# Stacking the state-space input over four phase pairs in a transformer layer kernel

## What was changed

u is projected in phase order (the moving operand is read with a stride of 8), copied to a staging buffer laid out by phase pairs (`ust` for strips 0 to 3, `u2` for the others), and from there 16 small transfers per strip on SyncE's queue stack four phase pairs of each group of 32 channels on 128 rows (`Vp`, `Vo`). The states and the history then take two matmuls of 128 rows instead of eight of 32. The history is worked off in 16 pieces of two strips each instead of 8 of four, and starts within strip 3. ssm_out splits the odd lags. The output bias is added to xr by GpSimd instead of by a matmul in `mix`. Cmod is filled by GpSimd instead of ScalarE, Bm by VectorE instead of GpSimd. ScalarE waits for the previous stacking before it overwrites the staging buffer. The scratch of the software DMA queue is set to 8192.

```diff
-    nc = bass.Bass("TRN2", target_bir_lowering=False)
+    nc = bass.Bass("TRN2", target_bir_lowering=False, dynamic_dma_scratch_size=8192)
...
+                def stack_u(s):
+
+                    wait_acc_free(sp, ("proj", s, 3))
+                    if s > NPREV:
+                        sp.wait_ge(s_mm, s - NPREV)
+                    src = u2[s % 2][:] if is_out(s) else ust
+                    for jj in range(4):
+                        for q in range(4):
+                            sp.dma_start(out=stacked(s)[(3 - q) * 32:(4 - q) * 32, jj],
+                                         in_=src[jj * 32:(jj + 1) * 32, q]).then_inc(v_in, 16)
...
-                                ins = pe.matmul(bank[:, 0:W], lhsT=w_inb[:, kt, c0:c0 + 128], rhs=tT[:, kt, 0:W],
+                                ins = pe.matmul(bank[:, 0:W].rearrange("p (r n) -> p r n", r=T),
+                                                lhsT=w_inb[:, kt, c0:c0 + 128], rhs=by_phase(tT[:, kt, 0:W]),
                                                 start=st, stop=sp_)
...
-                        for n in range(4):
-                            wait_acc_free(pe, ("proj", s, n))
+                        pe.wait_ge(v_in, 256 * (s + 1))
...
-                            for r in range(T):
-                                for jj in range(4):
-                                    ins = pe.matmul(BIG[:, jj, col:col + nch],
-                                                    lhsT=Wst[jj * 32:(jj + 1) * 32, ct, T - 1 - r, comp, :],
-                                                    rhs=uc[jj * 32:(jj + 1) * 32, :, r], start=r == 0, stop=r == T - 1,
-                                                    tile_position=(jj * 32, 0), skip_group_check=True)
+                            for jj in range(4):
+                                for h in range(2):
+                                    ins = pe.matmul(BIG[:, jj, col:col + nch], lhsT=Wst[:, 4 * ct + jj, comp, 1 - h, :],
+                                                    rhs=stacked(s)[:, jj, ct, h * nch:(h + 1) * nch], start=h == 0, stop=h == 1,
+                                                    skip_group_check=True)
...
+                    if h % 8 == 0:
+                        pe.wait_ge(v_in, 256 * (2 * ph + 2))
...
-                        for r in range(T):
-                            for jj in (2 * pair, 2 * pair + 1):
-                                ins = pe.matmul(BIG[:, jj, col:col + NPREV * NC],
...
+                        for jj in (2 * pair, 2 * pair + 1):
+                            for b in range(2):
+                                ins = pe.matmul(
+                                    BIG[:, jj, comp * 2 * NC:(comp + 1) * 2 * NC].rearrange("p (q n) -> p q n", q=2),
+                                    lhsT=Wst[:, 4 * ct + jj, comp, 1 - b, :], rhs=Vp[:, 2 * ph:2 * ph + 2, jj, ct, b * NC:(b + 1) * NC],
+                                    start=b == 0, stop=b == 1, skip_group_check=True)
...
-                        pe.matmul(out, lhsT=ones2[:], rhs=b0hl[:, h * 512:(h + 1) * 512], start=False,
-                                  stop=True).then_inc(acc_mm, 1)
...
-                proj(3, range(6))
+                for n in range(4):
+                    proj(3, (n,))
+                    if n > 0:
+                        history(n - 1)
+                proj(3, (4, 5))
+                history(3)
                 transposes("x", 4, (0, 1))
-                history(0)
+                history(4)
...
-                proj(4, (4, 5))
-                history(7)
-                proj(4, range(6, 10))
+                for n in range(4, 8):
+                    proj(4, (n,))
+                    history(8 + n)
+                proj(4, (8, 9))
                 states_turning(4, 5)
...
+                    if n == 0:
+                        if 0 < s < NPREV:
+                            act.wait_ge(v_in, 256 * s)
+                        elif s > NPREV + 1:
+                            act.wait_ge(v_in, 256 * (s - 1))
                     wait_acc_written(act, ("proj", s, n))
...
-                        pl.tensor_tensor(out=xr[r % 4][:], in0=xr[r % 4][:], in1=G0a[:], op=ALU.mult).then_inc(xr_g, 1)
+                        pl.tensor_tensor(out=xr[r % 4][:], in0=xr[r % 4][:], in1=G0a[:], op=ALU.mult).then_inc(xr_m, 1)
+                        pl.wait_ge(xr_m, r + 1)
+                        pl.tensor_tensor(out=xr[r % 4][:], in0=xr[r % 4][:], in1=ustB0[:], op=ALU.add).then_inc(xr_g, 1)
```

More of the change, by code:

```diff
@@ L1 @@
+import itertools
 import math
@@ L230, in _front @@
         G0a = sb("G0a", [128, D], F32)
-        b0hl = sb("b0hl", [64, D], BF16)
-        ones2 = sb("ones2", [64, 128], BF16)
+        zer = sb("zer", [64, 128], BF16)
+        ustB0 = sb("ustB0", [128, D], F32)
+        ust = ustB0[:].bitcast(BF16).rearrange("p (q c n) -> p q c n", q=4, c=4)
+        Vo = sb("Vo", [128, 4, 4, 2 * NC], BF16)
         cosT = sb("cosT", [128, 16, NC + 1], F32)
@@ L307, in _front @@
         w_glub = sb("w_glub", [128, 4, 512], BF16)
-        u2 = [sb("u%d" % i, [128, 4, 512], BF16) for i in range(2)]
+        u2 = [sb("u%d" % i, [128, 4, 4, 2 * NC], BF16) for i in range(2)]
         Hb = sb("Hb", [128, 16, 2, NC], BF16)
@@ L397, in proj_move @@
             if g[0] == "u":
-                return (u2[s % 2][:, g[1], 0:W] if is_out(s) else uprev[:, g[1], s * 512:(s + 1) * 512]), bank[:, 0:W]
+                return ((u2[s % 2][:] if is_out(s) else ust)[:, :, g[1], 0:W // 4],
+                        bank[:, 0:W].rearrange("p (q n) -> p q n", q=4))
             if g[0] == "q":
@@ L411, in proj_move, with stacked, by_phase @@
             return vt[:, c0, :, 0:64], bank[:, 0:128].rearrange("p (a b) -> p a b", b=64)
-        def chunks(ap):
-            return ap.rearrange("p (c r) -> p c r", r=T)
+        def stacked(s):
+            return Vo[:] if is_out(s) else Vp[:, s]
+        def by_phase(ap):
+            return ap.rearrange("p (n r) -> p r n", r=T)
         with nc.Block() as block:
@@ L469, in _ @@
                 sp.dma_start(out=Hs[:, 1], in_=dr["st_im"]).then_inc(c_st, 16)
+                stack_u(1)
                 for t in range(16, 20):
@@ L474, in _ @@
                     sp.dma_start(out=dr["vwin_s"][sq, 0:64, :], in_=dr["cv"][sq, 64:128, :]).then_inc(w_o, 16)
+                stack_u(2)
                 for t in range(20, 24):
                     load_x(t)
+                stack_u(3)
+                sp.wait_ge(v_in, 256 * NPREV)
+                sp.dma_start(out=ustB0[:], in_=dr["gbc"][1]).then_inc(p_b0, 16)
+                stack_u(4)
                 for s in range(NPREV, NSTRIP):
@@ L488, in _ @@
                     load_xr(s)
+                    if s + 1 < NSTRIP:
+                        stack_u(s + 1)
                     if s == SAMP - 2:
@@ L593, in state_tables @@
                     for g in groups:
-                        ct, k0 = g // 2, 4 * (g % 2)
+                        ct = g // 2
                         pe.wait_ge(d_xb, ct + 1)
                         bank = take_tp(("wst", g))
[L597 to L602, removed]
+                        for k, (jj, comp, par) in enumerate(itertools.product((2 * (g % 2), 2 * (g % 2) + 1), range(2), range(2))):
+                            ins = pe.transpose(out=bank[:, k * 128:(k + 1) * 128],
+                                               in_=Xb[:, ct, jj, comp, par].rearrange("p k a b -> p (k a b)"),
+                                               identity=identb[:])
                         ins.then_inc(tp_mm, 1)
                 def conv_tables():
-                    pe.wait_ge(a_cm, 2)
-                    pe.wait_ge(g_bm, 4)
+                    pe.wait_ge(g_cm, 2)
+                    pe.wait_ge(d_bm, 4)
                     for ct in range(4):
@@ L639, in history @@
                 def history(h):
-                    ct, pair = h // 2, h % 2
+                    ph, ct, pair = h // 8, h // 2 % 4, h % 2
                     if h == 0:
                         pe.wait_ge(tp_ev, TP_AT[("wst", 7)] + 1)
-                        for n in range(4):
-                            wait_acc_free(pe, ("proj", NPREV - 1, n))
+                    if h % 8 == 0:
+                        pe.wait_ge(v_in, 256 * (2 * ph + 2))
                     if h >= 2:
                         pe.wait_ge(hh_fr, h - 1)
-                    uc = chunks(uprev[:, ct, :])
                     for comp in range(2):
-                        col = comp * NPREV * NC
-                        for r in range(T):
-                            for jj in (2 * pair, 2 * pair + 1):
-                                ins = pe.matmul(BIG[:, jj, col:col + NPREV * NC],
-                                                lhsT=Wst[jj * 32:(jj + 1) * 32, ct, T - 1 - r, comp, :],
-                                                rhs=uc[jj * 32:(jj + 1) * 32, :, r], start=r == 0, stop=r == T - 1,
-                                                tile_position=(jj * 32, 0), skip_group_check=True)
```

(140 more changed lines are left out.)

52 lines of the change are left out of this document (14 added, 38 removed).

## The computation

```python
proj = x @ w_in                       # 1024 -> q 512, k 128, v 128, u 512
q, k, v, u = jnp.split(proj, [PROJ_Q, PROJ_Q + PROJ_KV, PROJ_Q + 2 * PROJ_KV], axis=-1)
a, new_k, new_v = attn(q, k, v)
# s5_mixer: 32 groups of 16 channels, each drives a complex state of 64
bu = einsum('blgc,gpc->blgp', ug, bb)             # re and im
h = associative_scan(combine, (a, bu), axis=1)
y = einsum('blgp,gcp->blgc', hr, c_re) - einsum('blgp,gcp->blgc', hi, c_im)
y = gelu(y + d_skip * u);  y = y * sigmoid(y @ w_glu + b_glu)
mix = jnp.concatenate([a, s], axis=-1) @ w_out
h = layer_norm(DN_ALPHA * x + mix, ln1_g, ln1_b)  # x is the normed input, gain and bias included
```

## Baseline

| what | value |
|---|---|
| time, three runs | 1146.97 us median (1146.8 to 1155.53) |
| profiled execution | 1149.99 us, span of its slowest core 1148.2 us |
| spans of the 8 cores | 1136.4 to 1148.2 us |
| busy: TensorE, VectorE, ScalarE, GpSimd | 973.5, 525.3, 382.2, 300.2 us |
| states matmuls (line 632) over the run | first at 235.8 us, last at 566.0 us |
| xr loads, 512 KB each, issue to landing | 12.6 us median |

### Profiler output for the unedited kernel

How to read it: one execution, slowest core, us unless ns; L and a number is a source line. 1 busy time by engine, 2 the same in 40 slices (tenths; PEclk the granted TensorE clock), 3 DMA queues, 4 the chain that set the end, 5 groups by cost and what they waited for, 6 DMA issues and landing times. The chain is left out here.

```text
span 1148.2 us, 21064 instructions; the slowest of 8 cores (1136.4 to 1148.2 us)
## 1 busy us (share of the span) xinstructions
PE 973.5 (85%) x7940; PEld 523.7 (46%) x7940; DVE 525.3 (46%) x923; ACT 382.2 (33%) x570; POOL 300.2 (26%) x270
## 2 busy tenths in 40 slices
PE   1664799678898898877756999999999999999996
PEld 1242222244354454454442656544656544656543
DVE  7991334535566566573622223255213255213255
ACT  6485212134543654635423123121213121213120
POOL 1693200112504205104020010443010443011343
PEclk9877565768988989978868999999999999999999
DMA  9830320267326142330572999511976521966121
GB/s 241 191 95 3 92 37 1 36 130 131 74 80 143 40 136 72 111 85 1 164 154 65 242 244 219 93 74 57 211 142 106 92 74 57 201 99 104 20 74 74
DMA packets 45618, 122.36 MB, mean 107 GB/s; under 512 B 7056, under 2 KB 18576, under 8 KB 45520
## 3 DMA queue, kind: packets, MB, share of 16 engines
q0 software_dynamic: 16592, 45.91, 25.6%
q1 hardware_dynamic: 28928, 75.10, 20.5%
HBM read 142.84 MB, written 30.10 MB: 151 GB/s over the span
## 5 line engine op out<-in xcount | busy, mean ns | idle before, releaser
L1876 PE MATMUL BIG<-d_hT,d_wgu 128*128 128x256 bf16 (+1 forms) x1376 | 232.9, 328 | 6.5 <-DVE d_actT L1979 6.5
L1876 PEld LDWEIGHTS BIG<-d_hT,d_wgu 128*128 128x128 bf16 x1376 | 135.4, 98 | 97.0 <-issue 7.5
L1888 PE MATMUL d_down<-d_wdn,d_actT 128*128 128x512 bf16 x792 | 171.4, 379 | 0.0
L1979 DVE TENSOR_TENSOR d_actT<-BIG,d_sgq 128x512 bf16<-128x512 f32 (+1 forms) x88 | 49.0, 558 | 168.5 <-PE BIG L1876 156.4
L1888 PEld LDWEIGHTS d_down<-d_wdn,d_actT 128*128 128x128 bf16 x792 | 77.5, 98 | 92.8
L1876 PE MATMUL ACC<-d_hT,d_wgu 128*128 128x256 bf16 (+1 forms) x688 | 118.0, 325 | 0.5 <-DVE d_actT L1979 0.5
L534 PE MATMUL TP<-identb,xb 128*128 128x128 bf16 x416 | 40.3, 259 | 80.1 <-ACT xb L892 34.6
L2004 POOL DMA_DIRECT2D d_wgu<-w_gate_up x62 | 33.0, 533 | 255.1 <-PE BIG L1876 172.3
L1907 ACT ACTIVATE d_sgq<-BIG 128x512 bf16<-128x512 f32 (+1 forms) x88 | 43.0, 490 | 168.4 <-PE BIG L1876 160.7
L552 PE MATMUL ACC<-tT,w_inb 128*128 128x512 bf16 (+1 forms) x288 | 79.9, 436 | 21.8 <-ACT tT L921 7.7
L1876 PEld LDWEIGHTS ACC<-d_hT,d_wgu 128*128 128x128 bf16 x688 | 67.3, 98 | 44.8 <-issue 1.0
(11 more groups left out here) (213 smaller groups left out, 1372.4 us busy)
## 6 DMA issues: line engine op xcount, KB each, us to landing
d_wgu<-w_gate_up POOLq DMA_DIRECT2D x66, 512.0 KB, 7.4
z_sc<-xr SPq DMA_DIRECT2D x18, 512.0 KB, 5.1
d_r1q<-z_sc SPq DMA_DIRECT2D x18, 512.0 KB, 13.0
xt<-xprev SPq DMA_DIRECT2D x16, 512.0 KB, 9.1
xt<-xmain SPq DMA_DIRECT2D x16, 512.0 KB, 6.6
xr<-xmain SPq DMA_DIRECT2D x16, 512.0 KB, 12.6
y_main<-d_yo SPq DMA_DIRECT2D x16, 512.0 KB, 2.6
wdn_bf<-w_down POOLq DMA_DIRECT2D x11, 512.0 KB, 10.2
```

The lines of the kernel that those rows point to most:

```text
L1876: ins = pe.matmul(gu_bank(u, g)[:, 0:cn], lhsT=wgu[b][:, kt, g * 128:(g + 1) * 128], rhs=hT[p % 2][:, kt, c0:c0 + cn], start=kt == 0, stop ...
L1888: ins = pe.matmul(dnb[h][:], lhsT=actT[:, j, n * 128:(n + 1) * 128], rhs=wdn[:, j, h * 512:(h + 1) * 512], start=j == 0, stop=j == NJ - 1)
L1979: dv.tensor_tensor(out=actT[:, j, c0:c0 + cn], in0=gu_bank(u, 1)[:, 0:cn], in1=sgq[u % 2][:, 0:cn], op=ALU.mult).then_inc(am, 1)
```

## Forecast, written ahead of the run

TensorE was taken to bound the history, VectorE to become the limit there afterwards, and TensorE to be nearly always busy in the output strips; 1147 - 46 - 24 = 1077 us, plus 3 for late stacking, gave 1080 us, range 1055 to 1112.

## Measured

Slower: a run takes 6.8% more time than it did.

The changed kernel takes 1278.39 us in the median of 4 runs (1226.9 to 1333.97) against 1151.25 us for the kernel before (1146.8 to 1252.25). In some executions of either kernel a die runs at a lower clock, which raises these medians; without those it is 1226.9 and 1229.18 us against about 1150, a ratio of 1.068 (95% interval 1.057 to 1.079). The profiled execution took 1229.18 us, its slowest core's span is 1227.6 us. The kernel became about 80 us slower, where 67 us less was forecast.

What follows compares the result with a forecast made beforehand.

Steps and rivals of the forecast that it cites:

- 46 in the front stage: Up to the first states: 46 us gained from the shorter history, its earlier start inside strip 3's projection, and GpSimd's bias rows going.
- 24 in the output strips: Four full output strips and the short last one: some 30 us gained from states and bias matmuls, 24 let through.
- 231 ns for each 256 columns, so the two row groups do not overlap in time: History stage before the change: 256 matmuls on 32 rows keep TensorE busy 59.1 us, read as row groups running one after another.
- The 14 to 16 us: History stage: TensorE's estimated time for the 128 matmuls of 128 columns left, at the same low clock.
- eighth of the issued columns: History stage: the share of columns TensorE still issues once the phases are stacked to 128 rows.
- VectorE's part: History stage: VectorE's 38.2 us grows to about 51 us, 16 pieces at 3.2 us, and becomes the limit beside the projections.
- the one behind it, said to stay: Stretch behind history, TensorE busy 10.78 of 26 us: stays, as it hangs on the next strip's layer norm.
- The 12.0 us counted for 31 of them: Output strips: the 31 bias matmuls cost TensorE 12.0 us and vanish.
- an addition of 2.35 us per tile: Output strips, GpSimd: four additions per strip, each as long as its gain multiply; slack for it, may delay first residual additions.
- The rival named: All nine strips: sixteen stacking transfers per strip exposed, 113 us lost against 70 gained, about 1190 us; slower 0.06.
- the 12.6 us assumed: Rival's time for the sixteen small transfers per strip, as long as the page's slow 512 KB loads.
- where the sum had 3: First strips: 3 us added for late stacking transfers, where ScalarE must wait before overwriting the staging buffer.

## Afterwards

### Why the prediction was wrong

**Main cause.** The change makes TensorE read the projection's moving operand with a step of 16 bytes, and that costs 1.80 ns a column: 288 matmuls of the u projection went from 79.9 to 249.5 us. With that read alone put into the kernel before, it took 1324.92 us in one run instead of 1153.67. With it alone taken out of the changed kernel, and the phase order made by ScalarE's copy instead, the changed kernel took 1093.39 us instead of about 1228. The prediction's sum, 1147 us less 46 in the front stage and 24 in the output strips, had no term for it: it costed the matmuls that were removed and none of those that were kept and read in another way, although the diff showed the step. In the changed kernel the first states matmul started at 270.9 us instead of 235.8, and the stretch from there to the last one grew from 330.2 to 379.3 us.

**The step of the reasoning that failed.** The prediction said that the history's 59.1 us for 256 matmuls are "231 ns for each 256 columns, so the two row groups do not overlap in time". They do overlap. In each piece of the history a row group needed 7.39 us for 4096 columns, 1.80 ns a column, the same as the 7.36 to 7.38 us for the 4096 columns of a projection group after the change. The states read the same way: 1024 matmuls of 64 columns over four row groups are 16,384 columns for each row group, in 31.3 us, 1.9 ns each. So the kernel before paid for the step too, but hid it behind two or four row groups working at once. Dividing busy time by matmuls made a slow read look like a lack of overlap. At the low clock it even gives nearly the right time: a straight projection group took 3.57 us for 4096 columns, so two row groups of 4096, one after the other, would have taken an estimated 7.1 us. Two signs in the kernel before spoke against it. The first 64 states matmuls, 4096 columns over four row groups, took 2.03 us at a granted clock of 0.50, where a straight group of 4096 columns took 3.57. And the history's pieces stayed at 7.39 us while the granted clock rose from 0.50 to 0.89 and the projections beside them went from 3.57 to 3.26 us. The change takes the step away from matmuls on 32 rows and gives it to matmuls on all 128 rows, where nothing hides it.

The Trainium skill, page "SBUF — State Buffer", section "Door 1: The DMA port swizzle", says that the memory works in 16-byte lines and that each line wants at least two accesses for full bandwidth. The step of 16 bytes agrees with it: one access per line, four times the time. With a step of 8 bytes, two accesses per line, the trace differs: eight matmuls took 3.78 us against 1.89 us read straight. The same note calls a stride of 8 bf16 elements free, and that is the step of this change, at 7.36 us. In both points the measurement decides.

**The size of the history.** The 14 to 16 us were right (13.9), but the "eighth of the issued columns" beside them was a slip: 128 matmuls of 128 columns are a quarter of 256 of 256. VectorE's part came to 42.2 us, not 51, since each multiply of half the width took 416 ns. The front stage did gain once the read was straight: the first states matmul started at 174.2 us instead of 235.8, 61.6 us earlier, where 46 were forecast. Two waits of TensorE for GpSimd's xb are part of the difference: the one of 17.0 us ahead of the history was gone, and the one behind it, said to stay, grew from 15.2 to 22.1 us.

**The output strips.** 24 us were forecast for them. The states fell to 11.1 us over the run, against 35.5, and the bias matmuls are gone, as said. The 12.0 us counted for 31 of them were too many: that row adds up 387 ns for each, while the neighbouring matmuls follow one another every 237 ns, so they held TensorE for an estimated 7 us. But with the projection put right, the stretch from the first to the last states matmul was 337.5 us, 7 us longer than the 330.2 before. The missed term is the product of yg and its gate sg that VectorE writes to catT: the change has it in phase order and puts it back in token order by writing with a step of 16 bytes. That took 59.4 us for all twenty, at a median of 0.4 us each before, with the mix waiting for it 30.4 us. Written straight, with the token order left out, the stretch was 314.2 us, 16 us shorter than before, and the kernel took 1068.64 us. That 1093.39 us, with the projection alone put right, lies inside the forecast's range of 1055 to 1112 is luck in part: the front stage gave 16 us more than forecast and the output strips 31 us less.

**GpSimd's slack.** The prediction gave GpSimd an addition of 2.35 us per tile because it had slack. The idle time was there, but not free. In the kernel before GpSimd ended its work on the first output strip's xr at 296.3 us, just as VectorE began to write catT. With the added 2.35 us per tile the two run into each other, and both slow down: 3.86 us for the addition against 2.35, 4.1 us for a catT write against 2.4 alone. The Trainium skill's page "GPSIMD Engine Reference", in its table of specifications, names this contention with VectorE instructions that have two SBUF inputs; the trace agrees.

**The rival named.** The forecast's way to slower was that the stacking transfers would be exposed. In the changed kernel they landed in 1.8 to 6.5 us, 1.9 in the median, far below the 12.6 us assumed. With the projection put right ScalarE waited for them once, 9.7 us, where the sum had 3. The outcome was slower for another reason.

### What to carry to other kernels

For every matmul that a change keeps, compare how it reads its moving operand; the new layout here moved a stepped read from one place to another and did not remove it. Put it where it is free, here in ScalarE's copy out of the accumulator, and not in an operand that TensorE reads again for each of four channel groups or in bf16 that VectorE writes. And when a group of small matmuls looks slow, compute the time per column of one row group before deciding that the groups don't overlap.

### What the runs showed of the hardware

- TensorE's moving operand in bf16 from SBUF, groups of eight 512-column matmuls: 1.89 us straight, 1.97, 3.78, 7.36 and 7.52 us with steps of 4, 8, 16 and 32 bytes. From 8 bytes on the time does not depend on the granted clock: 3.78 us at 1.00 and at 0.54, 7.36 us at 1.00 and at 0.50. Read straight, the eight took 3.57 us at 0.50.
- Row groups of 32 hide such a read: two of them ran 8192 columns with a step of 16 bytes in 7.39 us, and full-height matmuls ran 4096 such columns in 7.36 us.
- In the changed kernel, whose projections read with the step, the granted clock was 1.00 for the first 150 us, with TensorE busy 47.04 of the second 50 us; the kernel before had 0.76 and 0.62 in the second and third 50 us. It did not help, as the read sets the pace. From 200 to 300 us the changed kernel had 0.62 and 0.58.
- ScalarE reads the accumulator with a step of 32 bytes at no cost: 585 ns for 128x512 against 586.
- VectorE's bf16 product of 128x512 takes 2.4 us when written with a step of 16 bytes, 4.1 us beside GpSimd's work on xr, and 0.41 us in the median when written straight.
